# A decoder layer on eight cores: the last unit projected by token chunks, its last chunk and 16 output tiles merged into the last attention, the gate applied to output tiles

**Trace summary.** One profiled execution on the slowest core, in us unless ns is written; L12 is line 12 of the kernel. 1 busy time (PEld: TensorE's weight loads), 2 busy tenths in 40 slices (PEclk: granted clock), 3 DMA queues, 4 the chain that ended last, 5 costly groups with the idle time before them and its releaser, 6 DMA issues.

```text
span 2307.6 us, 51883 instructions; the slowest of 8 cores (2293.7 to 2307.6 us)
## 1 busy us (share of the span) xinstructions
PE 1984.5 (86%) x17441; PEld 1259.2 (55%) x17692; DVE 1176.7 (51%) x2337; ACT 1247.8 (54%) x2708; POOL 259.5 (11%) x217
## 2 busy tenths in 40 slices
PE   0068979888989989999999989899999999859999
PEld 0045445556464655657474657567667767734444
DVE  5665022354546645465656656656655654571121
ACT  0146127586877767676767655767755665540000
POOL 0011110001001010000001010110111010042330
PEclk9979989999999999999999999999999999959999
DMA  9984432112112011210212021433333120057784
GB/s 277 332 254 134 124 81 53 47 42 47 33 36 51 25 45 47 47 47 26 50 42 47 24 61 43 113 106 89 111 106 88 38 74 20 24 160 192 210 227 137
DMA packets 252239, 214.08 MB, mean 93 GB/s; under 512 B 27345, under 2 KB 216145, under 8 KB 249937
## 3 DMA queue, kind: packets, MB, share of 16 engines
q1 hardware_dynamic: 238162, 189.77, 30.7%
q10 hardware_dynamic: 13824, 20.98, 2.5%
HBM read 185.55 MB, written 25.17 MB: 91 GB/s over the span
## 4 chain that ended last, share of the span: by engine, by line
PE 70%; ACT 10%; issue 8%; DVE 5%; DMA 4%; SPq 2%; ACTq 1%; POOL 0%; another core or an unknown queue 0%; DVEq 0%; POOLq 0%
PE ps L1087 17%; PE ps L1091 16%; PE ps L1206 9%; PE ps L1145 5%; PE ps L1135 5%; PE ps L1026 4%; PE ps L1156 4%; PE ps L1105 4%; ACT P L663 4%; DMA hT<-w_ada 2%; PE ps L1114 2%; ACT M L701 1%; DVE P L911 1%; DMA stg<-w_out 1%; DVE RP L775 1%
## 5 line engine op out<-in xcount | busy, mean ns | idle before, releaser
L663 ACT ACTIVATE P<-ps,small 128x128 bf16<-128x128 f32 (+2 forms) x1088 | 454.5, 479 | 254.5 <-PE ps L1105 104.9
L1087 PE MATMUL ps<-W,hT 128*128 128x128 bf16 x8192 | 498.1, 220 | 0.0
L1091 PE MATMUL ps<-hT,W 128*128 128x512 bf16 x2000 | 481.7, 385 | 7.8 <-ACT P L663 4.6
L1087 PEld LDWEIGHTS ps<-W,hT 128*128 128x128 bf16 x8192 | 473.9, 98 | 19.4 <-issue 3.2
L701 ACT ACTIVATE M<-ps 128x512 bf16<-128x512 f32 (+3 forms) x640 | 319.6, 537 | 152.7 <-PE ps L1145 123.1
L532 POOL CAST W<-stg 128x1024 bf16<-128x1024 f32 (+1 forms) x150 | 172.1, 1174 | 1636.3 <-PE ps L1087 755.6
L1091 PEld LDWEIGHTS ps<-hT,W 128*128 128x128 bf16 x2048 | 196.7, 99 | 220.4 <-issue 14.8
L1135 PE MATMUL ps<-RP,P 128*128 128x129 bf16 x2176 | 234.4, 225 | 67.6 <-DVE P L911 45.3
L943 DVE TENSOR_SCALAR_CACHE_REDUCE M<-RI,small 128x384 uint8<-128x384 f32 (+7 forms) x196 | 282.3, 1472 | 0.2
L911 DVE TENSOR_TENSOR P<-P,mask 128x512 bf16<-128x512 bf16 (+1 forms) x320 | 217.7, 697 | 102.5 <-ACT P L663 99.8
L1135 PEld LDWEIGHTS ps<-RP,P 128*128 128x128 bf16 x2176 | 167.4, 100 | 163.3 <-issue 94.1
(11 more groups left out here) (120 smaller groups left out, 1976.6 us busy)
## 6 DMA issues: line engine op xcount, KB each, us to landing
stg<-w_in SPq DMA_DIRECT2D x144, 512.0 KB, 5.2
hT<-w_ada SPq DMA_DIRECT2D x32, 1024.0 KB, 24.1
M<-w_ada SPq DMA_DIRECT2D x64, 256.0 KB, 3.1
stg<-w_out SPq DMA_DIRECT2D x32, 512.0 KB, 7.0
M<-x SPq DMA_DIRECT2D x64, 256.0 KB, 5.0
out<-mask ACTq DMA_DIRECT2D x64, 256.0 KB, 5.1
RI<-x SPq DMA_DIRECT2D x10, 1024.0 KB, 19.7
mask<-x SPq DMA_DIRECT2D x4, 1024.0 KB, 10.0
```

The costliest lines, as they stand in the source:

```text
L663: ins = e.activation(out=Pt[k % 4][:, lo:hi], in_=PS[n % 3][:, lo:hi], func=AF.Exp, bias=biasc[:, bcol:bcol + 1], scale=1.0)
L1087: ins = e.matmul(out=bank[:, b * 128:(b + 1) * 128], lhsT=hT[:, dh, tb * 128:(tb + 1) * 128], rhs=W[r][:, dh, :], start=(dh == 0), stop=(d ...
L1091: ins = e.matmul(out=bank, lhsT=W[r][:, dh, :], rhs=hT[:, dh, i * 512:(i + 1) * 512], start=(dh == 0), stop=(dh == 15))
```

**Old kernel.**

| | before |
|---|---|
| median of 3 runs | 2306.3 us (2304.78 to 2351.22) |
| the profiled execution | 2309.18 us, span 2307.6 us |
| spans of the 8 cores | 2293.7 to 2307.6 us |
| TensorE busy | 1984.5 us (86%) |
| ScalarE, VectorE, GpSimd busy | 1247.8, 1176.7, 259.5 us |
| chain that ended last | TensorE 70%, ScalarE 10%, issue 8%, VectorE 5%, transfers 4% |

**Task.**

```python
h = _rms_norm(x, g_norm) * (1.0 + scale) + shift      # shift, scale, gate from silu(c) @ w_ada + b_ada
proj = h @ w_in                                       # 2048 tokens x 2048 @ 2048 x 9296
qa, ka, va, za, q_idx, k_idx, w_idx, qb, kb, vb, zb = jnp.split(proj, COL_SPLITS, axis=-1)
...
ya = _dsa_attention(qa, ka, va, q_idx, k_idx, w_idx, ...)   # 8 heads: each query sees its top-256 keys
yb = _moba_attention(qb, kb, vb, ...)                       # 8 heads: own block and top-3 past blocks
ya = ya * jax.nn.silu(za)
yb = yb * jax.nn.silu(zb)
y = jnp.concatenate([ya, yb], axis=-1) @ w_out        # 2048 x 2048 @ 2048 x 2048
return x + gate[:, None, :] * y
```

**Patch.** Unit 15 is projected in the order of `CHUNK_MAJOR`: q, k, v and z of tokens 0 to 511, then of the next 512, and so on. Three of its four chunks stay in phase 15. The fourth stands in phase 16, ahead of 16 output tiles (tokens 0 to 511, all four column blocks), which are merged with the attention of unit 15. The other 48 output tiles follow. A chunk's columns of hT are free once that chunk is projected, so that GpSimd casts a quarter of the output weights into them after each chunk. The gate is no longer multiplied into the weights: VectorE multiplies each output tile by it and then adds x. The output tiles use three PSUM banks (3 to 5), three input and three output buffers, where there were four of each. The read-back of the attention output is cut in four parts by tokens. The staging of the output weights has two pairs of buffers. The waits of the last attention are by chunk.

```diff
+CHUNK_MAJOR = (0, 4, 10, 8, 1, 5, 11, 9, 2, 6, 12, 14, 3, 7, 13, 15)
+def sequence(p):
+    return CHUNK_MAJOR if p == 15 else range(16)
 def projections(p):
-    for m, g in enumerate(GROUPS):
+    for m in sequence(p):
...
+def output_tiles():
+    yield 40.0, None
+    for nt in range(16):
+        yield 3.5, ("F", nt)
+def out_tile(nt):
+    return nt // 4 % 4, 4 * (nt // 16) + nt % 4
...
 def steps(p):
+    if p >= 15:
+        last = list(projections(15))
+        cut = [step for _, step in last].index(("H", 3, 0))
+        fill = last[:cut] if p == 15 else [(cost, ("last",) + step) for cost, step in last[cut:]] + [(28.0, None)]
...
+    if p == 16:
+        parts.append(list(output_tiles()))
...
 # SyncE
+                if ph == 15:
+                    for cc in range(14):
+                        load_wo(cc)
                 if ph == 16:
                     e.wait_ge(*v_y.at(14, 3, 1))
                     e.wait_ge(*t_pv.at(14, 39))
                     e.wait_ge(*t_proj.at(15, 15))
...
-                    for n in range(2):
-                        e.dma_start(out=yTb[n], in_=y_v[:, 4 * n:4 * n + 4, :]).then_inc(*d_yr.up("all"))
+                    for c in range(4):
+                        for n in range(2):
+                            e.dma_start(out=yTb[n][:, :, 512 * c:512 * (c + 1)], in_=y_v[:, 4 * n:4 * n + 4, 512 * c:512 * (c + 1)]).then_inc(*d_yr[c].up())
+                        if c == 0:
+                            for nt in range(3):
+                                load_xo(nt)
+                            for cc in range(14, 16):
+                                load_wo(cc)
...
 # GpSimd
-            e.wait_ge(*t_proj.at(15, 15))
-            e.wait_ge(*a_ring.at(RING[12, "GM", 3]))
             for cc in range(16):
+                e.wait_ge(*t_proj.at(15, CHUNK_MAJOR[cc // 4 * 4 + 3]))
                 for hf in range(2):
-                    e.wait_ge(*d_w[hf].at("wo", cc))
-                    e.tensor_tensor(out=wob[:, 8 * hf:8 * hf + 8, cc * 128:(cc + 1) * 128], in0=stg[hf],
-                                    in1=gatebc[:, cc * 128:(cc + 1) * 128].unsqueeze(1).to_broadcast([128, 8, 128]),
-                                    op=ALU.mult).then_inc(*p_wo.up(cc, hf))
+                    e.wait_ge(*d_wo[cc % 2][hf].at(cc))
+                    e.tensor_copy(out=wob[:, 8 * hf:8 * hf + 8, cc * 128:(cc + 1) * 128], in_=stgo[cc % 2][hf]).then_inc(*p_wo.up(cc, hf))
...
 # VectorE
+            def gate_and_add(nt):
+                dc, tb = out_tile(nt)
+                sl = nt % 3
+                e.wait_ge(*t_out.at(nt))
+                if nt >= 3:
+                    e.wait_ge(*d_out[sl].at(nt - 3))
...
+                e.tensor_tensor(out=ots[sl], in0=PS[3 + nt % 3], in1=gatebc[:, dc * 512:(dc + 1) * 512], op=ALU.mult).then_inc(*v_gated.up(nt))
+                e.wait_ge(*d_xo[sl].at(nt))
+                e.wait_ge(*v_gated.at(nt))
+                e.tensor_tensor(out=ots[sl], in0=ots[sl], in1=xos[sl], op=ALU.add).then_inc(*v_out.up(nt))
...
-                e.tensor_tensor(out=ots[sl], in0=PS[nt % 4], in1=xos[sl], op=ALU.add).then_inc(*v_out.up(nt))
+                    elif s[0] == "F" and s[1]:
+                        gate_and_add(s[1] - 1)
...
 # TensorE
+            def output(nt):
+                dc, tb = out_tile(nt)
+                if nt % 16 == 0:
+                    e.wait_ge(*d_yr[nt // 16].at())
+                    e.wait_ge(*a_ring.at(RING[16, "YT", nt // 16]))
+                if nt < 16 and nt % 4 == 0:
+                    e.wait_ge(*p_wo.at(4 * dc + 3, 1))
+                if nt >= 3:
+                    e.wait_ge(*v_gated.at(nt - 3))
...
+                for mh in range(16):
+                    y = yTa[:, mh, tb * 128:(tb + 1) * 128] if mh < 8 else yTb[(mh - 8) // 4][:, mh % 4, tb * 128:(tb + 1) * 128]
+                    ins = e.matmul(out=PS[3 + nt % 3], lhsT=y, rhs=wob[:, mh, dc * 512:(dc + 1) * 512], start=(mh == 0), stop=(mh == 15))
...
+                    elif s[0] == "F":
+                        output(s[1])
...
-            e.wait_ge(*a_ring.at(RING[16, "YT", 3]))
-            e.wait_ge(*d_yr.at("all"))
-            for nt in range(64):
+            for nt in range(16, 64):
+                output(nt)
```

More of the change, by code:

```diff
@@ L89, in merged @@
             yield cost, step
+def sequence(p):
+    return CHUNK_MAJOR if p == 15 else range(16)
 def projections(p):
-    for m, g in enumerate(GROUPS):
+    late = None
+    for m in sequence(p):
+        g = GROUPS[m]
         yield 1.75, ("H", m, 0)
-        if 1 <= m <= 8:
-            yield 0.22, ("N", m - 1)
+        if late is not None:
+            yield 0.22, ("N", late)
         if p < 8 and m == 9:
@@ L100, in projections @@
         yield 1.75, ("H", m, 1)
+        late = m if m < 8 else None
         if g[0] == "z":
             yield 0.0, ("Z", int(g[1]))
-        if m in (3, 7, 13, 15):
+        if p < 15 and m in (3, 7, 13, 15):
             yield 0.0, ("W", (3, 7, 13, 15).index(m))
@@ L183, in steps @@
         parts.append(list(gate_columns(p)))
-    return [step for _, step in merged(*[part for part in parts if part])] + ([("BM", 0), ("BM", 1)] if p < 8 else [])
+    if p == 16:
+        parts.append(list(output_tiles()))
+    order = [step for _, step in merged(*parts)] + ([("BM", 0), ("BM", 1)] if p < 8 else [])
+    return [(15, step[1:]) if step[0] == "last" else (p, step) for step in order]
 ORDER = [steps(p) for p in range(17)]
 RING = {}
-for _p in range(17):
-    for _s in ORDER[_p]:
+for _ph in range(17):
+    for _p, _s in ORDER[_ph]:
         if _s[0] in ("S", "L", "N", "GT", "BM", "MT", "GM", "YT"):
@@ L194 @@
 CHUNK = {}
-for _p in range(8):
-    for _s in ORDER[_p]:
+for _ph in range(8):
+    for _p, _s in ORDER[_ph]:
         if _s[0] == "L":
@@ L205 @@
 for _p in range(16):
-    for _m in range(16):
-        _b = 4 + _m % 2 if _p < 8 else (4, 5, 3)[(16 * (_p - 8) + _m) % 3]
+    for _i, _m in enumerate(sequence(_p)):
+        _b = 4 + _i % 2 if _p < 8 else (4, 5, 3)[(16 * (_p - 8) + _i) % 3]
         BANK[_p, _m] = _b
@@ L210 @@
         _user[_b] = (_p, _m)
+FLAT = [(_p,) + _s for _ph in range(17) for _p, _s in ORDER[_ph]]
+SQUARES = [(_s[0], _s[2]) for _s in FLAT if _s[1] == "H" and _s[3] == 1 and _s[2] < 8]
+SCALES = [_s for _s in FLAT if _s[1] in ("N", "Z")]
 def build_nc():
@@ L264, in build_nc @@
         ksb = sb("ksb", [128, 8], BF16)[:, :]
-        small = sb("small", [128, 434], F32)
+        ot = sb("ot", [128, 512], F32)[:, :]
+        small = sb("small", [128, 430], F32)
         PS = [es.enter_context(nc.psum_tensor("ps%d" % i, [128, 512], F32))[:, :] for i in range(8)]
@@ L300, in build_nc @@
         yTb = [RP_t[0][:, 0:8192].rearrange("p (a t) -> p a t", a=4), W_t[:, :].rearrange("p (a t) -> p a t", a=4)]
-        xos = [M[:, 1024 * i:1024 * (i + 1)].bitcast(F32) for i in range(4)]
-        ots = [mask_t[:, 1024 * i:1024 * (i + 1)].bitcast(F32) for i in range(4)]
+        stgo = [stg, [M[:, 2048 * i:2048 * (i + 1)].bitcast(F32).rearrange("p (a n) -> p a n", a=8) for i in range(2)]]
+        xos = [M[:, 4096:5120].bitcast(F32), bmT_t[:, 0:1024].bitcast(F32), bmT_t[:, 1024:2048].bitcast(F32)]
+        ots = [sqt_t[:, :].bitcast(F32), sd, ot]
         wob = hT
@@ L324, in build_nc @@
         ksum = small[:, 374:382]
-        rden = [small[:, 430 + 2 * i:432 + 2 * i] for i in range(2)]
+        rden = [tmp16[:, 2 * i:2 * i + 2] for i in range(2)]
         scr = [dict(rmax=small[:, b:b + 1], rmin=small[:, b + 1:b + 2], w0=small[:, b + 2:b + 3], mid=small[:, b + 3:b + 4],
@@ L338, in build_nc @@
         d_ys = [Sem("d_ys%d" % i, 16) for i in range(4)]
-        d_yr = Sem("d_yr", 16)
+        d_yr = [Sem("d_yr%d" % c, 16) for c in range(4)]
         d_gada = [Sem("d_gada%d" % i, 16) for i in range(2)]
         d_gb = Sem("d_gb", 16)
-        d_xo = [Sem("d_xo%d" % i, 16) for i in range(4)]
-        d_out = [Sem("d_out%d" % i, 16) for i in range(4)]
+        d_wo = [[Sem("d_wo%d%d" % (i, hf), 16) for hf in range(2)] for i in range(2)]
+        d_xo = [Sem("d_xo%d" % i, 16) for i in range(3)]
+        d_out = [Sem("d_out%d" % i, 16) for i in range(3)]
         t_mod = Sem("t_mod")
@@ L369, in build_nc @@
         v_out = Sem("v_out")
+        v_gated = Sem("v_gated")
         p_const = Sem("p_const")
@@ L396, in released @@
         def released(p, m):
+            if p == 16:
+                return v_proj.at("z", 15, 3)
             if PREV[p, m] is None:
@@ L462, in load_gate, with load_wo, load_xo @@
                 e.dma_start(out=gadaw[n % 2], in_=wada_d[kh * 128:(kh + 1) * 128, 4096 + 512 * q:4608 + 512 * q]).then_inc(*d_gada[n % 2].up(n))
-            for p in range(17):
-                if p == 9:
+            def load_wo(cc):
+                for hf in range(2):
+                    if cc >= 2:
+                        e.wait_ge(*p_wo.at(cc - 2, hf))
+                    elif cc == 0:
+                        e.wait_ge(*p_cast.at(72, hf))
+                    elif hf == 0:
```

(107 more changed lines are left out.)

15 lines of the change are left out of this document (8 added, 7 removed).

**Forecast.** The prediction took the chain from exponential to mask to values to bound phase 16's last attention. Saving 40 us there and about 4 us of weight waits, against under 1 us, it summed to about 45 us less: 2261 us, range 2246 to 2286.

**After the run.** Run time went down by 1.0%.

The changed kernel took 2283.5 us (median of 5 runs, the least 2280.08) against 2306.16 us of the kernel before on the same chips. The ratio is 0.9897, with a 95% interval of 0.9882 to 0.9911: about 1% faster.

A forecast was written before the change was run, and what follows sets the result against it.

The forecast's parts named there:

- TensorE waits for masked tiles in the last attention: Phase 16, 2012 to 2076 us: the chain from exponential to mask to values bounds TensorE, with 23.4 us of waiting.
- The step that failed: Phase 16: its 64 us hold work worth about 16 us at full clock, so projection and output tiles can fill it.
- booked 40 us for filling it: Phase 16: 94 us with the merged work where 134 us stood, so 40 us go, the clock's return included.
- the sign of the other reading: Phase 16, a 20 us window: VectorE busy 17.85 us while GpSimd was busy 14.41; quoted without a term.
- the 64 assumed: Phase 16 before the change: the last attention takes 64 us.
- not 94: Phase 16 with the merged work: 16 + 14 + 56 = 86 us, plus 8 us, makes 94 us.
- the remarks that casts slow its masks and that it keeps 40 attention tiles for less projection: Phase 15: shorter by 14 us, with masks slowed by casts and all 40 attention tiles; only the range's upper side allowed.
- The output stage's wait for weights: Output stage: about 4 us of waiting in one window goes, since GpSimd casts the weights earlier.
- the 45 us that were forecast: Whole kernel: the sum of the terms, about 45 us less, just at the 2% bound.
- under 1: At the end of the kernel: a second VectorE operation costs under 1 us.
- The gap before the first output tile: Phase 16, projection's end to first output tile: about six attention tiles stand alone while the read-back lands, 8 us added.
- The feared side: Merged phase 16: VectorE's single order blocks, clock near 0.54, 86 us of work take about 160; kernel near 2327 us.

**Why the prediction was right in its direction and its range, and wrong in where the gain comes from.**

The main cause of the measured 1% is that GpSimd stopped multiplying the gate into the output weights beside the attention. With that alone, a cast in its place, no gate and nothing merged, the kernel before took 2285.96 us in its profile, where it had taken 2309.18 (ratio 0.9929); with the multiplication put back into the changed kernel it took 2304.4 us (ratio 1.0014), though the changed order has all 32 multiplications beside masks and the kernel before had 10 there. The rest of the change brought the smaller part: over phases 15 and 16 and the first 16 tiles the kernel before took 194.8 us, with the cast alone 180.9, and with the whole change 172.1. So 13.9 us are the cast's, and 8.8 us come on top of it. Those are the merged tiles' doing: with the 16 tiles left unmerged and all else changed, that stretch took 183.6 us, so that merging them brought 11.5 us, and the rest took 2.7 us more than the cast alone.

Point by point:

- That TensorE waits for masked tiles in the last attention was right, and so was the falling wait: 23.4 us before, 7.3 us after. The step that failed is that the prediction took this wait as idle time that other matmuls can fill, and booked 40 us for filling it. It even quoted the sign of the other reading, VectorE 17.85 us busy in a 20 us window in which GpSimd was busy 14.41, and gave it no term. A full mask took 1209 ns there in the mean and 688 ns one phase earlier. The mean hides two cases: of the 224 full masks of that phase on the eight cores, 155 took 0.68 to 0.69 us, and the 69 that began while a multiplication was running on GpSimd took 1.46 to 2.85. With GpSimd's multiplications cut to a few columns, the unfilled phase shrank from 60.4 to 43.9 us by itself.
- That term was also too large as a size. The attention phase took 60.5 us, not the 64 assumed; with the merged work it took 99.0 us, not 94. With the moved work, one chunk and 16 tiles, at 14.3 and 55.3 us, that makes 31 us instead of 40. With the cast alone, and nothing put into it, the phase took 46.2 us, so that some 14 of the 31 need no merging.
- Phase 15, the last projection's, got no term, only the remarks that casts slow its masks and that it keeps 40 attention tiles for less projection. Both were true. It should have lost 14.3 us and lost 5.2 (78.0 to 72.8), so 9 us were given back. This is the second half of the miss. Without the masks of the last two units its three chunks took 63.9 us instead of 72.8; with hardly any casts, 69.2 us, so that some 3.6 us are the casts'. With all four chunks in phase 15 and hardly any casts, the phase took 77.9 to 78.4 us, so that the order by chunks is not to blame. What is left is density: the same chain of exponential, mask and values beside three quarters of the matmuls.
- The output stage's wait for weights, put at 4 us, was worth some 1.6 us: 56.4 us became 55.3 for the first 16 tiles, and 171.4 became 170.9 for the rest. The 4 us were read on the slowest core; the median core had less of it.
- Sum by stages: 31 us, less 9, plus 1.6, is 23.6 us. The kernels' medians differ by 22.7 us, half of the 45 us that were forecast (the terms named there, 40 and 4 less under 1, make 43 to 44). That the time lies in the range, 2.5 us below its upper end, is luck in part: the upper side had been left wide for phase 15, and much of the gain came by a cause that had no term.
- The gap before the first output tile was put at 8 us, and that held: from the last projection matmul to the first output matmul it took 5.9 to 8.2 us on the eight cores. The whole stretch of the fourth chunk, with this gap, takes 26.5 us. Neither removing the wait for the read-back (25.2 us), nor the casts (25.9), nor the masks (26.0) shortened it by much. The granted clock in it was 0.88, and what sets its length stays open.
- The feared side, one order on VectorE that blocks tiles and masks with the clock near half, did not come: the granted clock on core 0 was 0.88 to 1.00 in the mean of every stage (0.61 in the first 7.4 us of output tiles), and one output tile in the merged stretch waited for a store, for 3.7 us on VectorE.

**What to carry to other kernels.**

Before filling a stage in which TensorE waits for another engine, ask whether that engine's operations take as long there as elsewhere; a mean of 1209 ns against 688 ns for the same shape was the sign here that some of them were held up, and removing that brought more than filling. Then look at single operations and at what ran when they began, since a mean hides that most of them were not delayed. GpSimd's work on the weights cost VectorE's masks, which have two SBUF inputs, so it was worth making it short, or giving it to an operation that reads PSUM: here the gate as a VectorE operation on the output tile in PSUM costs 0.69 us beside 3.46 us of matmuls. And when work is moved out of a stage to fill another, the stage that is thinned needs its own term.

**What the runs showed of the hardware.**

The masks, which read two SBUF tensors, slow down beside GpSimd; the two operations with an input in PSUM that can be compared do not. Beside the multiplications, in the changed kernel with the multiplication put back, a full mask took 1633 ns instead of 688 and one of 128 columns 1569 ns instead of some 290. The scaling of the attention output, which reads PSUM, kept 346 ns, and the norm's scaling of 512 columns 742 ns (750 ns elsewhere). Beside casts of 1.12 us the full mask's mean was 766 to 786 ns.

It is a wait and not a lower rate. One of GpSimd's multiplications and one full mask of the kernel before (start, length):

```profile
2049.76 2.34 POOL L571 TENSOR_TENSOR hT<-stg,RI 128x1024 bf16<-128x1024 f32 x1 [0.61 <-DMA stg<-w_out]
2050.41 2.24 DVE L911 TENSOR_TENSOR P<-P,mask 128x512 bf16<-128x512 bf16 x1
```

The multiplication ends at 2052.10 us and the mask at 2052.65. In the last attention of the kernel before, on the eight cores, all 69 full masks that began while GpSimd was multiplying ended 0.546 to 0.551 us after that multiplication's end; masks of 128 columns ended 0.147 to 0.150 us after it. The 155 full masks that began at another time took 0.677 to 0.694 us, also where a multiplication began before they ended. So whichever began first was not held up, and a mask behind a multiplication paid what was left of it. With casts in the same place the full masks that were delayed ended 0.538 to 0.543 us after a cast's end, so that what a mask can lose is bounded by the length of the cast.

That the two get in each other's way is what the Trainium skill says in "SBUF — State Buffer", section "Who interferes with whom": "A DVE instruction with two SBUF inputs contends with a GpSimd instruction that reads SBUF". It also says there that one with at most one SBUF input, outside the two-port modes, does not; the 346 ns that stayed agree.

The effect goes both ways in the means: GpSimd's multiplication took 2541 to 2673 ns in the changed kernel with the multiplication put back, against 2351 ns in the output stage of the kernel before, where VectorE has no masks:

```profile
L571 POOL TENSOR_TENSOR hT<-stg,RI 128x1024 bf16<-128x1024 f32 x22 | 51.4, 2351 | 129.0 <-DMA stg<-w_out 129.0
```
